# Decoder block on 8 cores: the value products of dilations 1 and 4 share two PSUM banks, and SyncE moves sums and reciprocals

**Profile.** How to read it: one execution, slowest core, us unless ns; L and a number is a source line. 1 busy time by engine, 2 the same in 40 slices (tenths; PEclk the granted TensorE clock), 3 DMA queues, 4 the chain that set the end, 5 groups by cost and what they waited for, 6 DMA issues and landing times.

```text
span 1869.5 us, 33158 instructions; the slowest of 8 cores (1837.0 to 1869.5 us)
## 1 busy us (share of the span) xinstructions
PE 1710.4 (91%) x11460; PEld 892.2 (48%) x11460; DVE 848.9 (45%) x1122; ACT 771.5 (41%) x1361; POOL 600.1 (32%) x509
## 2 busy tenths in 40 slices
PE   3988798899888988859999999999999999999997
PEld 1544454465555555535444444444444444444443
DVE  3655553398988889974504124123032141240102
ACT  3745454487667777624203213123033131231221
POOL 2221132115434445444314315324233142241330
PEclk8998898899999999979999999999999999999998
DMA  9797995577887986653365345542643464445433
GB/s 221 191 176 149 188 209 120 167 183 193 210 217 180 231 214 198 189 183 119 121 235 209 140 165 197 203 167 104 237 158 134 182 237 165 156 152 203 127 133 113
DMA packets 145617, 330.70 MB, mean 177 GB/s; under 512 B 72672, under 2 KB 90528, under 8 KB 134064
## 3 DMA queue, kind: packets, MB, share of 16 engines
q1 hardware_dynamic: 135984, 283.54, 45.4%
q0 software_dynamic: 9472, 45.03, 14.3%
HBM read 314.55 MB, written 62.59 MB: 202 GB/s over the span
## 4 chain that ended last, share of the span: by engine, by line
PE 69%; DMA 15%; POOL 5%; issue 4%; DVE 3%; ACT 2%; SPq 1%; DVEq 0%; ACTq 0%; POOLq 0%
PE ps L1091 24%; PE ps L1015 23%; PE ps L995 6%; PE ps L934 4%; POOL att L783 4%; DMA vs<-vst 4%; DMA rec<-recs 4%; PE ps L1058 3%; PE ps L976 3%; DMA dn<-acc 2%; DMA recs<-rdn 2%; PE ps L925 2%; DMA xt<-x_own 2%; PE ps L909 1%; PE ps L1039 1%
## 5 line engine op out<-in xcount | busy, mean ns | idle before, releaser
L1091 PE MATMUL ps<-W2b,aT 128*128 128x512 bf16 x2048 | 443.3, 379 | 0.0
L1015 PE MATMUL ps<-hn2T,W1b 128*128 128x512 bf16 x1984 | 439.8, 379 | 0.0
L804 POOL TENSOR_TENSOR aT<-rl 128x512 bf16<-128x512 f32 x256 | 274.5, 1082 | 503.5 <-ACT rl L1262 503.5
L1226 ACT ACTIVATE P<-ps 128x1024 bf16<-128x1024 f32 x288 | 279.1, 1021 | 140.1 <-PE ps L1039 139.7
L1091 PEld LDWEIGHTS ps<-W2b,aT 128*128 128x128 bf16 x2048 | 200.4, 98 | 241.6
L1015 PEld LDWEIGHTS ps<-hn2T,W1b 128*128 128x128 bf16 x1984 | 193.3, 98 | 230.8
L1496 DVE TENSOR_TENSOR h<-h,ps 128x512 f32<-128x512 f32 x64 | 44.0, 688 | 510.0 <-PE ps L1091 510.0
L1262 ACT ACTIVATE rl<-ps 128x512 f32<-128x512 f32 x256 | 151.5, 597 | 284.8 <-PE ps L1015 244.0
L1451 DVE TENSOR_TENSOR P<-P,wt 128x1024 bf16<-128x1024 bf16 x288 | 243.0, 858 | 41.4 <-ACT P L1226 34.8
L1058 PE MATMUL ps<-P,vaug 128*128 128x128 bf16 (+1 forms) x1920 | 179.9, 234 | 51.4 <-DVE acc L1478 24.0
L976 PE MATMUL ps<-hnT,wqk 128*128 128x512 bf16 x768 | 215.0, 387 | 1.1 <-issue 1.1
(11 more groups left out here) (96 smaller groups left out, 1391.1 us busy)
## 6 DMA issues: line engine op xcount, KB each, us to landing
W2b<-w2s SPq DMA_DIRECT2D x128, 512.0 KB, 5.5
W1b<-w1s SPq DMA_DIRECT2D x62, 1024.0 KB, 7.1
vaug<-vs SPq DMA_DIRECT2D x12, 1536.0 KB, 9.8
xt<-x_own SPq DMA_DIRECT2D x32, 512.0 KB, 8.2
h<-x_res SPq DMA_DIRECT2D x32, 512.0 KB, 7.4
out<-ot SPq DMA_DIRECT2D x32, 512.0 KB, 4.5
vs<-vst SPq DMA_DIRECT2D x48, 288.0 KB, 6.7
rec<-recs POOLq DMA_DIRECT2D x24, 512.0 KB, 7.1
```

The costliest lines, as they stand in the source:

```text
L804: gp.tensor_tensor(out=aT[:, f, :], in0=rl[n % 2][:], in1=rl[n % 2][:], op=ALU.mult).then_inc(aT_done, 1)
L1015: m = pe.matmul(ps[:, bk, :], lhsT=W1b[w1_buf(n)][:, c, cc * 128:(cc + 1) * 128], rhs=hn2T[T % 2][:, c, :], start=c == 0, stop=c == 7)
L1091: m = pe.matmul(ps[:, blk, :], lhsT=aT[:, f, blk * 128:(blk + 1) * 128], rhs=W2b[n % NW2][:, cc, :], start=g == 0 and cc == 0, stop=g == 7 ...
L1226: act.activation(out=P2[U % 4][:], in_=ps[:, sA:sA + 2, :], func=AF.Exp).then_inc(exp_done, 1)
```

**Timings so far.**

| what | before |
|---|---|
| three timed executions | 1870.99, 1857.41, 1872.72 us, median 1870.99 |
| profiled execution, slowest core | span 1869.5 us (the eight cores: 1837.0 to 1869.5 us) |
| mean granted TensorE clock of the cores | 0.969 to 0.982 of full speed |
| TensorE (PE) busy | 1710.4 us, 91% |
| VectorE (DVE) busy | 848.9 us, 45% |
| ScalarE (ACT) busy | 771.5 us, 41% |
| GpSimd (POOL) busy | 600.1 us, 32% |

**Reference program.**

```python
DILATED_PATTERNS = ((128, 1), (512, 4), (2048, 16))    # BATCH 4, SEQ 8192, D_MODEL 1024, 12 heads of 64
hn = rms_norm(h, norm1_g)
proj = hn @ w_in                                       # q, k, v (768 columns each), u and z (256 each)
# for each dilation d: query t attends to keys t, t-d, ..., t-128*d with an ALiBi penalty
# p = exp(scores - m); l = sum(p); o = p @ v / l; lse = m + log(l)
w = softmax(stack(lses, axis=0), axis=0)
attn = sum(w[..., None] * stack(outs, axis=0), axis=0)   # = sum of p @ v over the dilations / sum of l
gmlp = chunked_spatial_gating(u, z, ln_g, ln_b, w_s, b_s)
h = h + concatenate([rms_norm(attn, ag), rms_norm(gmlp, gg)]) @ w_out
h = h + square(relu(rms_norm(h, norm2_g) @ w_ff1)) @ w_ff2   # D_FF 4096
return rms_norm(h, final_norm_g)
```

**Change tried.** Dilations 1 and 4 are worked through by blocks of 512 tokens: two units of dilation 1, then two of dilation 4 (one block of each of the four residues, so each tile of a dilation 4 unit is of 128 queries instead of some of 256), and their products with v accumulate in banks 4 and 5, one for each head, which VectorE copies once in four units, without the additions of dilation 4. The copy of block t waits for the scalings of the accumulator's earlier pair up to block t alone. Dilation 16 stays as it was. The values are loaded in five parts instead of three, and the transfers of sums and reciprocals go from GpSimd's queue to SyncE's.

```diff
@@ -52,6 +52,7 @@
 
 
 FIRST_BLOCK = {1: 15, 4: 3, 16: 0}
+V_PARTS = [(0, 0, 8, 5), (0, 8, 17, 13), (1, 0, 2, 7), (1, 2, 5, 15), (2, 0, 2, 23)]
 KEY_BLOCKS = {1: 17, 4: 20, 16: 32}
 
 
...
@@ -478,7 +479,7 @@
         if d == 1:
             return [[(0, 16 + 4 * g + j) for j in range(4)] for g in range(4)]
         if d == 4:
-            return [[(r, 4 + j) for j in range(4)] for r in range(4)]
+            return [[(r, 4 + t) for r in range(4)] for t in range(4)]
         return [[(4 * g + j, 1) for j in range(4)] for g in range(4)]
 
     def qk_tiles(d, u):
@@ -493,9 +494,23 @@
 
         (r, b), (r1, b1) = q_groups(d)[u // 2][2 * (u % 2):2 * (u % 2) + 2]
         if r1 == r:
-            return [(r, b, 128, 0, 2, True, False), (r, b - 1, 0, 0, 1, False, True), (r, b1, 384, 1, 1, False, True)]
+            return [(r, b, 128, 0, 2, True, False), (r, b - 1, 0, 0, 1, False, False), (r, b1, 384, 1, 1, False, False)]
         return [(r, b - 1, 0, 0, 1, True, False), (r, b, 128, 0, 1, False, True),
                 (r1, b1 - 1, 256, 1, 1, True, False), (r1, b1, 384, 1, 1, False, True)]
+
+    def slot_unit(k):
+
+        if k >= 16:
+            return 2, k - 16
+        t, w = divmod(k, 4)
+        return w // 2, 2 * t + w % 2
+
+    SLOT_OF = {slot_unit(k): k for k in range(24)}
+    ACC_P = 16
+
+    def acc_count(P, k, hh):
+
+        return P * ACC_P + (2 * (k // 4) + hh + 1 if k < 16 else 8 + k - 16 + 1)
 
     def queries(t, d, r, b, n):
 
@@ -506,7 +521,7 @@
         return t[:, :].rearrange("p (c r i) -> p r c i", r=16, i=8)[:, r, :, :]
 
     def unit_ix(P, pi, u):
-        return P * 24 + pi * 8 + u
+        return P * 24 + SLOT_OF[(pi, u)]
 
     units2 = [(h, g) for h in range(2) for g in range(8)]
 
@@ -539,18 +554,39 @@
             sp.wait_ge(gst_done, G + 1)
             sp.dma_start(out=mixs[row_tile(j), :, 6:8, :], in_=gst[:]).then_inc(gst_out, 16)
 
-        def load_values(P, pi):
+        def load_values(P, part):
             s, p = divmod(P, 6)
+            pi, b0, b1, last_slot = V_PARTS[part]
             d = PATTERNS[pi]
             if P >= 1:
-                sp.wait_ge(pv_mm, 24 * (P - 1) + 8 * (pi + 1))
-            lo = s * 2048 + FIRST_BLOCK[d] * 128 * d
-            src = vs[p, lo:s * 2048 + 4096, :]
+                sp.wait_ge(pv_mm, 24 * (P - 1) + last_slot + 1)
+            lo = s * 2048 + (FIRST_BLOCK[d] + b0) * 128 * d
+            src = vs[p, lo:lo + (b1 - b0) * 128 * d, :]
             if d == 1:
-                sp.dma_start(out=vaug[pi][:], in_=src.rearrange("(b i) c -> i b c", i=128)).then_inc(va_in[pi], 16)
+                sp.dma_start(out=vaug[pi][:, b0:b1, :], in_=src.rearrange("(b i) c -> i b c", i=128)).then_inc(va_in[part], 16)
             else:
-                sp.dma_start(out=vaug[pi][:].rearrange("p (b r) c -> p b (r c)", r=d),
-                             in_=src.rearrange("(b i r) c -> i b (r c)", i=128, r=d)).then_inc(va_in[pi], 16)
+                sp.dma_start(out=vaug[pi][:, b0 * d:b1 * d, :].rearrange("p (b r) c -> p b (r c)", r=d),
+                             in_=src.rearrange("(b i r) c -> i b (r c)", i=128, r=d)).then_inc(va_in[part], 16)
+
+        def fetch_sums(Q):
+
+            sp.wait_ge(acc_done, (Q + 1) * ACC_P)
+            sp.dma_start(out=dn[0:64, :], in_=acc[Q % 2][64:65, 0, :].rearrange("o (x j) -> o x j", j=32)).then_inc(dn_in, 16)
+            sp.dma_start(out=dn[64:128, :], in_=acc[Q % 2][0:1, 1, :].rearrange("o (x j) -> o x j", j=32)).then_inc(dn_in, 16)
+
+        def store_reciprocals(Q):
+
+            sp.wait_ge(rdn_done, Q + 1)
+            if Q >= 1:
+                sp.wait_ge(rec_in, 32 * Q)
+            sp.dma_start(out=recs[:, :].rearrange("h (x j) -> (h x) j", j=32), in_=rdn[:]).then_inc(recs_out, 16)
+
+        def broadcast_reciprocals(Q):
+            sp.wait_ge(recs_out, 16 * (Q + 1))
+            if Q >= 1:
+                sp.wait_ge(attn_done, 8 * Q)
+            for hh in range(2):
+                sp.dma_start(out=rec[64 * hh:64 * hh + 64, :], in_=recs[hh:hh + 1, :].broadcast_to([64, 2048])).then_inc(rec_in, 16)
 
         def load_halo_keys(P):
             s, p = divmod(P, 6)
@@ -604,26 +640,25 @@
         sp.wait_ge(xs_done, 48)
         sp.wait_ge(uz_mm, UZ_IX[("uz", 10, 3)] + 1)
         load_values(0, 0)
+        load_values(0, 1)
         sp.wait_ge(kh_out[0], 64)
         sp.wait_ge(kh_out[1], 64)
         load_halo_keys(0)
         sp.wait_ge(qsum_done, 8)
         sp.wait_ge(kv_mm, len(KV))
-        load_values(0, 1)
+        load_values(0, 2)
+        load_values(0, 3)
         store_gate(9)
         store_keys(0)
         sp.wait_ge(gmn_done, 8)
-        load_values(0, 2)
+        load_values(0, 4)
         store_gate(10)
 
-        for P in range(12):
-            if P >= 1 and P + 1 < 12:
-                load_values(P, 2)
-            if P + 1 < 12:
-                load_halo_keys(P + 1)
-            if P == 11:
-                load_values(P, 2)
-                break
+        for P in range(11):
+            if P >= 1:
+                fetch_sums(P - 1)
+                load_values(P, 4)
+            load_halo_keys(P + 1)
             if P == 7:
                 sp.wait_ge(att_out, 96)
                 sp.wait_ge(gst_out, 128)
@@ -631,10 +666,16 @@
                 load_wof(0)
                 load_wof(1)
             load_values(P + 1, 0)
+            if P >= 1:
+                store_reciprocals(P - 1)
+            load_values(P + 1, 2)
+            if P >= 1:
+                broadcast_reciprocals(P - 1)
             if P in (8, 9):
                 load_wof(3 * P - 22)
                 load_wof(3 * P - 21)
             load_values(P + 1, 1)
+            load_values(P + 1, 3)
             if P in (8, 9):
                 load_wof(3 * P - 20)
             if P == 10:
@@ -677,20 +718,27 @@
         for blk in range(4):
             load_x(0, blk)
         sp.dma_start(out=g2bc[:], in_=g2_d).then_inc(g2_in, 16)
+        fetch_sums(10)
+        load_values(11, 4)
         sp.wait_ge(pv_mm, 264)
         issue_w1(0, 0)
+        store_reciprocals(10)
         issue_w1(0, 1)
+        broadcast_reciprocals(10)
         store_att(10)
         issue_w1(0, 2)
         issue_w1(0, 3)
         sp.wait_ge(qk_mm, 288)
         sp.wait_ge(bias_done, 288)
-        sp.wait_ge(pv_mm, 272)
+        sp.wait_ge(pv_mm, 264 + 14)
         issue_w1(0, 4)
         issue_w1(0, 5)
         sp.wait_ge(pv_mm, 288)
+        fetch_sums(11)
         for blk in range(4):
             load_x(1, blk)
+        store_reciprocals(11)
+        broadcast_reciprocals(11)
         issue_w1(0, 6)
         issue_w1(0, 7)
         store_att(11)
@@ -755 (the same three functions leave the program of GpSimd)
...
@@ -843,10 +873,6 @@
         gp.wait_ge(kh_out[1], 64)
         load_bias(1)
         for P in range(12):
-            if P >= 1:
-                fetch_sums(P - 1)
-                store_reciprocals(P - 1)
-                broadcast_reciprocals(P - 1)
             if P + 2 < 12:
                 load_weights(P + 2)
             if 1 <= P < 11:
@@ -869,12 +895,6 @@
         for T in range(8):
             for f in range(32):
                 square_relu(T, f)
-                if (T, f) == (0, NF + 1):
-                    fetch_sums(11)
-                if (T, f) == (0, NF + 4):
-                    store_reciprocals(11)
-                if (T, f) == (0, NF + 6):
-                    broadcast_reciprocals(11)
             if T + 2 < 8:
                 square_attn(T + 2)
 
@@ -1042,27 +1062,46 @@
         def pv(P, pi, u):
             d = PATTERNS[pi]
             U = unit_ix(P, pi, u)
+            k = U % 24
+            t, w = divmod(k, 4)
             pe.wait_ge(bias_done, U + 1)
-            if u == 0:
-                pe.wait_ge(va_in[pi], 16 * (P + 1))
-            if U < 2:
+            for part, k0 in enumerate((0, 5, 2, 6, 16)):
+                if k == k0:
+                    pe.wait_ge(va_in[part], 16 * (P + 1))
+            if U == 0:
                 uz_left(pe, len(UZ) - 1)
                 uz_left(pe, len(UZ) - 2)
-            if U >= 2:
-                pe.wait_ge(acc_done, U - 1)
+            if k > 17:
+                pe.wait_ge(acc_done, acc_count(P, k - 2, 0))
+            elif k >= 16:
+                pe.wait_ge(acc_done, acc_count(P, 15, k - 16))
             vb = vaug[pi]
             for hh in range(2):
-                for r, kb, col, q, nq, first, last in pv_tiles(d, u):
-
-                    o = q * 256 + hh * 128 if d == 16 else hh * 256 + q * 128
-                    m = pe.matmul(ps[:, 4 + U % 2, o:o + nq * 128], lhsT=vb[:, vid(d, r, kb), 64 * hh:64 * hh + 128],
+                if k < 16 and w == 0 and U > 0:
+
+                    if t > 0:
+                        pe.wait_ge(acc_done, acc_count(P, k - 4, hh))
+                    else:
+                        pe.wait_ge(acc_done, acc_count(P - 1, 22 + hh, 0))
+                for i, (r, kb, col, q, nq, first, last) in enumerate(pv_tiles(d, u)):
```

(71 more changed lines are left out.)

**Forecast.** VectorE (some 36.5 us a pair) and a 39.2 us transfer loop were taken to bound the attention stage. At 35.5 to 36 us a pair, eleven pairs save about 36 us: 1871 - 36 = 1835 us, range 1814 to 1858.

**Effect.** The edit cost 1.9% of the run time.

The changed kernel took 1896.48 us (median), the kernel before 1868.28 us beside it: a ratio of 1.0186, 95% interval 1.0137 to 1.0234. The change was forecast to save some 36 us (1835 us); it cost 28 us.

A forecast was written before the change was run, and what follows sets the result against it.

The forecast's parts named there:

- a loop of fetch, reciprocal, store, broadcast and scaling: Attention stage: sums fetched 39.2 us after those of the pair before; fetch to broadcast, broadcast and scaling fill 38.2 us.
- VectorE: Attention stage, second bound: multiplications, additions and copies make some 36.5 us of VectorE work a pair.
- gains over 10 us of slack: Transfer loop: a pair's first copy comes three units later and needs two of eight scalings, giving over 10 us of slack.
- the small fetch, issued ahead of the large value load: SyncE's order: fetching sums before the large load should bring them in before the reciprocal's place.
- the 2.76 us: TensorE's wait behind a copy held up by the late reciprocal; forecast to go with the earlier fetch.
- the transfers keep their length: Transfer loop: unstated assumption; the forecast gave fetch to broadcast 16.5 us, broadcast 8.2 us, and no lengthening on SyncE.
- 5.4 us less of VectorE's work a pair: Attention stage: removing eight additions of dilation 4 saves 5.4 us of VectorE a pair; 35.5 to 36 us a pair expected.
- the hand-over of the banks: Attention stage, against the gain: TensorE must wait for both bank copies every fourth unit; no size given.
- the products small: TensorE, against the gain: 16 more scores products and 16 more value products a pair, small beside the units' 0.6 us.
- the additions of dilation 16 are slowed while GpSimd scales: VectorE in dilation 16: additions slowed beside the scaling stay, part of why 35.5 to 36 us a pair was expected.
- The strongest way to the other side: SyncE holds value loads behind reciprocal and scaling; TensorE waits some 3 us a pair; 1900 us. Slower by over 1%: 0.05.

**Why the prediction was wrong.**

The forecast was 1835 us, the measurement 1896 us, and the kernel got slower instead of faster. The main cause is the move of sums and reciprocals to SyncE: with the banks and units of before and only this move the kernel was 2.75% slower (interval 2.1 to 3.4%), and with the merged banks and the transfers left on GpSimd it was level with before (ratio 0.9975, 0.9941 to 1.0009).

- The forecast said that two things bounded the attention stage: a loop of fetch, reciprocal, store, broadcast and scaling, 39.2 us a round, and VectorE. The loop was right: before, GpSimd's fetch stood behind the scaling and waited for nothing more but once, for 0.6 us, and after, a round took 43.9 us. VectorE was right only in part, as the fifth point says.
- That this loop "gains over 10 us of slack", because the first copy of a pair comes later and needs only two of the eight scalings, is the step that failed. The loop closes at a second place that the forecast did not price: the transfers stand in one queue in program order. SyncE waits for the scaling, to store att, before it comes to the next fetch (90.2 us of waiting in 320 us), so relaxing the copy's wait left that way closed. On GpSimd the order was just the same, scaling ahead of the next fetch; there the slack that came was 8.9 us in six rounds, not 10 us in each. With the store of att moved behind the fetch the kernel took 30 us less; with it moved so that neither fetch nor reciprocals wait for the scaling, and the first loads of the next stage moved too (the loop cut), it was 2.5% faster than the changed kernel and 0.7% faster than before (ratio 0.9928, 0.9892 to 0.9963). Between these two the first six rounds differ by 0.6 us, so the move behind the fetch did nearly all of it there.
- That the small fetch, issued ahead of the large value load, would land before the reciprocal's place was wrong. It took 9.2 to 11.2 us in five rounds after, against 8.1 to 9.9 us in five rounds before, and the 2.76 us that TensorE lost there became 5.39 us in the round looked at. In the changed kernel VectorE stood 40.9 us in 350 us for it, before 6.5 us.
- That the transfers keep their length was assumed and wrong. The time from broadcast to scaling went from 7.6 to 10.8 us when it shared SyncE's queue with the value loads; in the kernel with the move alone it was above all the 16 KB store, issued 0.5 us behind a value load, that took 11.36 and 11.58 us instead of 4.5 to 8.6 us. The Trainium skill, DMA: Bandwidth & Descriptors, section "Queues, rings and completion order", says that a DMA engine takes the descriptors of one queue in ring order and goes round between queues at packet boundaries; the traces agree, since what grew most in each kernel (the 1 MB broadcast in one, the 16 KB store in the other) had a value load ahead of it in the same queue. No run took the loads away, so that this is the reason is read from the traces and not isolated.
- That 5.4 us less of VectorE's work a pair is worth 3 us a pair was wrong too, and this term was hidden behind the loop. VectorE's time did go (848.9 to 790.5 us), but from units in which it was not the limit. Where GpSimd scaled nothing beside them, TensorE was busy 5.65 of the 5.67 us of four units of dilations 1 and 4 before, VectorE 5.28. With the merge these four units took not less but some 0.3 us more (5.72 us before, 6.03 us with the transfers on GpSimd, 6.04 us with the loop cut, medians), about 1.2 us a pair: TensorE has more and smaller products, and it waits for the hand-over of the banks, both copied at once, every fourth unit, behind a multiplication that waits for ScalarE. The forecast named both and called the products small. VectorE was the limit at dilation 16 while GpSimd scaled (10.40 of 10.40 us), where the merge takes nothing away. Putting the copies ahead of the multiplication that waits for ScalarE brought the four units to 5.81 us from copy to copy and the kernel to 0.9872 of before (0.9807 to 0.9937).
- That the additions of dilation 16 are slowed while GpSimd scales was misread: two additions took 1.27 us beside the scaling and 1.28 us without. It is the multiplications there that were slowed, as the last section shows.
- The strongest way to the other side was named nearly right: SyncE in order, 1900 us. But it had TensorE waiting for values; it stood behind a copy that waited for the sums, and between 400 and 720 us the trace shows no wait of TensorE for values, so that its number came this near is in part luck. It got a chance of 5%, although the rows that the forecast used showed a loop with 1 us of slack (38.2 of 39.2 us) whose transfers were about to change queue.

What stays open: how the 37.6 us of a pair divide once the loop is cut (mean of pairs 1 to 7 on eight cores; 38.1 before). A couple of dilation 16 took 3.5 us with the scaling beside it and 2.7 us without (medians before). With the loop cut the scaling lay more beside the other units, and the eight units of dilation 16 took 11.8 us instead of 13.2, the sixteen others 25.8 instead of 24.9. Of the 13.3 us between first and twelfth fetch that this kernel gained on before (476.8 to 463.5 us), the first six rounds give 3.0 and the last one 9.4 (84.7 to 75.3 us); in the slower, changed kernel that last round was as short, 75.6 us. No run separates the shift of the scaling, the merge and the order of the last loads.

**What to carry to other kernels.**

A loop of small transfers must be followed through the program order of the queue that issues them, not only through the semaphores of the buffers: one wait placed ahead of the next round's first transfer closes the loop again. Before a small transfer that others wait for is moved to another queue, list what stands ahead of it there, both waits and bulk loads. Merging evacuations (the copies out of PSUM banks) saves an engine's busy time but makes the hand-over coarser, so compare the time from hand-over to hand-over, not the sum of instructions, and ask first whether that engine is the limit in the very units that lose the work.

**What the runs showed of the hardware.**

The waiting cost TensorE more than its length, through the clock. After it had stood 5.39 us, its next six products with the values took 1.18 us (timeline of the kernel after, 470 to 487 us); in the kernel before six of the same form, behind a wait of 2.76 us, took 0.60 us:

```profile
478.92 1.18 PE L1097 MATMUL ps<-P,vaug 128*128 128x256 bf16 x6 [5.39 <-DVE acc L1503]
```

The granted clock of the stretch 478 to 482 us was 0.50, the lower of its two levels (1.2 against 2.4 GHz), and 1.00 again from 486 us; in the columns below, one row for each stretch of 4 us, it stands between POOL and the DMA share:

```profile
470.00:474.00 4.00, 3.38 (x43) 2.08 (x40) 0.69 (x1) 3.01 (x4) 0.00 (x0) 1.00 1.04 201
...
478.00:482.00 4.00, 3.06 (x15) 1.76 (x15) 2.58 (x5) 0.00 (x0) 0.50 (x1) 0.50 1.03 340
...
486.00:490.00 4.00, 3.61 (x43) 2.51 (x43) 2.05 (x4) 2.48 (x4) 0.49 (x1) 1.00 0.74 175
```

Such stretches are in the mean clock between 400 and 720 us, which was 0.93 after against 0.98 before and 0.99 with the loop cut.

In the rounds of the loop a fetch of 16 KB (two transfers of 8 KB) took 8.1 to 9.9 us before and 9.2 to 11.2 us after, nearly as long as the broadcast of 1 MB (8.2 us at 606.23 before, 11.08 us at 487.24 after). Its size told little of its time while the engines that move it were 0.74 to 0.81 busy.

GpSimd's scaling slowed VectorE's multiplications, not its additions. The timeline of the kernel before, 572 to 592 us, has two multiplications and two additions while GpSimd scales (575.71 to 589.17 us), and two of each without it:

```profile
573.93 1.28 DVE L1478 TENSOR_TENSOR acc<-acc,ps 128x512 f32<-128x512 f32 x2
...
578.75 2.36 DVE L1451 TENSOR_TENSOR P<-P,wt 128x1024 bf16<-128x1024 bf16 x2
581.03 1.27 DVE L1478 TENSOR_TENSOR acc<-acc,ps 128x512 f32<-128x512 f32 x2
...
590.48 1.28 DVE L1451 TENSOR_TENSOR P<-P,wt 128x1024 bf16<-128x1024 bf16 x2
```

Two multiplications of this form took 2.36 us beside the scaling and 1.28 us without; two additions took 1.27 and 1.28 us.
